# Six weight tiles side by side behind each full-width norm, with PSUM banks dealt from a table

## The chip, the cores and the metric

The kernel runs as one program on one core of a Trainium2 chip. Its time is the device time of one execution in microseconds (us); the number compared is the median over several executions. Five engines work side by side: TensorE (PE) multiplies matrices, VectorE (DVE) and ScalarE (ACT) do elementwise work, GpSimd (POOL) adds and multiplies in the background, and SyncE (SP) issues the transfers (DMA) from main memory (HBM).

## The reference, cut to what matters

The kernel computes a decoder trunk of two layers on 272 tokens (16 meta tokens and 256 inputs) with 1024 features:

```python
for layer in range(DEPTH):                        # DEPTH = 2
    h = rms_norm(r, norm_mix_pre[layer])
    proj = h @ w_in[layer]
    (q_lat, kv_lat, k_pe, dq, dk, dv, g_a, g_b) = jnp.split(proj, SPLIT_POINTS, axis=-1)
    ... # two attention branches: MLA on rms_norm(q_lat), rms_norm(kv_lat); differential attention on dq, dk, dv
    mix = (sigmoid(g_a) * out_a + sigmoid(g_b) * out_b) @ w_out[layer]
    r = r + rms_norm(mix, norm_mix_post[layer])
    h = rms_norm(r, norm_ffn_pre[layer])
    gu = h @ w_gate_up[layer]
    ff = (silu(gu[..., :D_FF]) * gu[..., D_FF:]) @ w_down[layer]
    r = r + rms_norm(ff, norm_ffn_post[layer])
return r[:, N_META:N_META + s, :]
```

## The kernel before

Features lie on the 128 partitions, tokens along the free axis, so the residual and the normed activations are 8 chunks of 128 x 272. In layer 1 most work leaves the 16 meta tokens out and is 256 wide. Every number that goes into a matrix product is split into a high and a low part (`w_hi` and `w_lo` for weights, `h_hi` and `h_lo` for activations), and a product is three matmuls: high by high, high by low, low by high.

**Weights** arrive in slots of 128 x 1024. SP loads a slot into `w_raw` (4 buffers), ACT rounds it to `w_hi` (8 buffers, line 344), and DVE subtracts to get `w_lo` (line 700). Each engine's program says by hand when it handles which slot: DVE is 6 slots ahead of the tile that it is evacuating, ACT 7. A raw buffer is loaded again when DVE has made the low part of the slot in it; a `w_hi` buffer is written again when PE is done with the slot.

**Tiles.** A tile is 128 output features: with 8 chunks, 24 matmuls into one PSUM bank. The function `tile` (lines 1119 to 1126) does them one tile at a time, in the calls that the trace shows at lines 1115 to 1117. Tile number t goes to bank t mod 4, and `bank_free` (line 1107) makes PE wait until tile t-4 has been evacuated by DVE. DVE counts evacuations in the one semaphore `tile_free`, in the order of its program. Banks 4 to 7 belong to attention, and bank 7 also to the norms (their sums and their spread factors).

**Names of tiles**, in PE's order within a layer: `lat` 0 to 5 (the two latents and the rope key), `dq` 0 to 3, `dk` 0 to 3, then in turns `uq` (short tiles of 9 matmuls), `dv`, and `ukv` (6 matmuls), then 16 `gate` tiles with attention between them, `oa`, `ob`, `out`, then 44 `gu` tiles (gate and up of the feed-forward part), then `down`.

**Behind a norm over all features** the next activations come chunk by chunk: DVE's `residual` (line 725) makes the residual, ACT its high part and its square, DVE the low part. So that PE has work while the chunks arrive, `first_tiles` (lines 1128 to 1152) takes several tiles side by side, chunk by chunk: four tiles of `gu` in each layer and four of `lat` in layer 1, two in two other places. The matmuls of `first_tiles` are lines 1145 (high part of the chunk) and 1149 (low part). At the last chunk PE first adds up the squares (line 1164), later it spreads the norm's factor over the partitions (line 1183) into bank 7. DVE copies the factor (`take`, line 713) and multiplies it in when it evacuates a tile: line 718 for most tiles, line 1053 for `gu`.

**What DVE does between evacuations** matters here. In `pair` (lines 1040 to 1057) it evacuates a `gu` tile, makes the low part of a slot, evacuates the next, and so on:

```python
if not first:
    split(s + AHEAD, i, RING)
for k, buf in ((0, gbuf), (1, ubuf)):
    ...
    dve.tensor_tensor(buf[:, j % 2, t0:], ps[(t + k) % BANKS][:, t0:TOK], rstd_h[:, t0:], ALU.mult).then_inc(tile_free, 1)
    if k == 0:
        split(s + 1 + AHEAD, i, RING)
```

For `lat` it evacuates (line 718), makes the low part of a slot, and makes the low part of the latent (line 826), tile by tile. After the four `dq` tiles it takes the reciprocals of the latent norms (line 708), and PE spreads these factors inside the second `dk` tile (`latent_spreads`, line 1231).

The functions that the change touches, with the line numbers of the profile:

Of the kernel before, what the change touches and what calls it, by code (L numbers as in the profile page):

```python
# [23 lines left out]
P = 128  # L24
# [22 lines left out]
RING, RAW, AHEAD, BANKS = 8, 4, 6, 4  # L47
HI_AHEAD = AHEAD + 1
# [58 lines left out]
class Plan:  # L107
# [3 lines left out]
    def __init__(self):  # L111
# [16 lines left out]
        self.slots = len(self.slot_done)  # L128

# [18 lines left out]
def build_trunk(nc: bass.Bass, xT, weights, gains, lam_in, consts, gain_rows, out):  # L148
# [4 lines left out]
    with ctx:  # L153
# [113 lines left out]
        block = ctx.enter_context(nc.Block())  # L267

# [64 lines left out]
        def _(act):  # L333
# [75 lines left out]
            for l in range(DEPTH):  # L409
# [122 lines left out]
                def square_tile(K, t, m):  # L532
# [8 lines left out]
                    else:  # L541
                        act.wait_ge(pe_done, plan.tile_done[t])
                        square(K, m, ps[t % BANKS][:, t0:TOK], t0)
# [138 lines left out]
        def _(dve):  # L682
# [32 lines left out]
            def evac(t, dst, factor, rows=slice(0, P), t0=0):  # L715

                dve.wait_ge(pe_done, plan.tile_done[t])
                dve.tensor_tensor(dst, ps[t % BANKS][rows, t0:TOK], factor, ALU.mult).then_inc(tile_free, 1)  # L718
# [78 lines left out]
            for l in range(DEPTH):  # L797
# [41 lines left out]
                v = step(dve.tensor_tensor(b_t[64:96, 0, :], ps[t % BANKS][64:96, 0:TOK], rs_q[64:96, :], ALU.mult))  # L839
# [6 lines left out]
                for st, base_c in (("dq", 0), ("dk", 4)):  # L846
# [4 lines left out]
                    for i in range(4):  # L851
# [3 lines left out]
                        v = step(dve.tensor_tensor(b[:, i, c0:], ps[t % BANKS][:, c0:TOK], rs_d[:, c0:], ALU.mult))  # L855
# [15 lines left out]
                for st, i in TURNS:  # L871
# [15 lines left out]
                    else:  # L887
                        for j in (2 * i, 2 * i + 1):
                            t = TL("uq", j)
                            dve.wait_ge(pe_done, plan.tile_done[t])  # L890
                            if j < 2:

                                products = step(dve.tensor_tensor(rot["uq"][:, j, t0:], ps[t % BANKS][:, t0:TOK], rs_q[:, t0:], ALU.mult))
                                evac(t, q_rot[:, j, t0:], rc_q[:, t0:], t0=t0)
                            else:

                                h = 2 * j - 4
                                dve.tensor_tensor(q_t[0:NOPE, h, t0:], ps[t % BANKS][0:NOPE, t0:TOK], rstd_q[0:NOPE, t0:], ALU.mult)
# [123 lines left out]
                def to_y(K, t, m):  # L1022
# [4 lines left out]
                    dve.tensor_copy(y[:, m, t0:], ps[t % BANKS][:, t0:TOK]).then_inc(tile_free, 1)  # L1027
# [12 lines left out]
                def pair(j, i=None, first=False):  # L1040
# [7 lines left out]
                    for k, buf in ((0, gbuf), (1, ubuf)):  # L1048
# [4 lines left out]
                        dve.tensor_tensor(buf[:, j % 2, t0:], ps[(t + k) % BANKS][:, t0:TOK], rstd_h[:, t0:], ALU.mult).then_inc(tile_free, 1)  # L1053
# [14 lines left out]
                with dve.Fori(0, 5) as i:  # L1068
# [34 lines left out]
        def _(pe):  # L1103
# [3 lines left out]
            def bank_free(t, i=None, per=0):  # L1107
                if t >= BANKS:
                    pe.wait_ge(tile_free, t - BANKS + 1 + (0 if i is None else per * i))

            def block(t, n, at, width, hi, lo, t0, first, last):

                dst = ps[t % BANKS][0:width, t0:TOK]
# [5 lines left out]
            def tile(t, n, at, width, src, t0, i=None, per=0, inside=None):  # L1119

                bank_free(t, i, per)
                for k, (a, b) in enumerate(src):
                    if inside and k in inside:
                        inside[k]()
                    mm = block(t, n, at + k * width, width, a, b, t0, k == 0, k == len(src) - 1)
                mm.then_inc(pe_done, 1)

            def first_tiles(tiles, ready, before=None, spread_factors=None):
# [5 lines left out]
                bank_free(tiles[-1][0])  # L1134
                hi_sem, lo_sem, base = ready
                for k in range(KC):
# [4 lines left out]
                    for j, (t, n, src, t0) in enumerate(tiles):  # L1141
                        if spread_factors and k == KC - 1 and j == 2:
# [453 lines left out]
```

## Time and profile before

| what | value |
|---|---|
| median of 3 runs | 834.81 us (834.68 to 834.93) |
| the profiled execution's own time | 835.24 us |
| its span in the trace | 833.5 us |
| PE busy | 819.0 us, 98% of the span, 6453 matmuls |
| DVE busy | 595.0 us, 71% |
| ACT busy | 452.5 us, 54% |
| POOL busy | 122.8 us, 15% |
| chain that ended last | PE 82%, DVE 11%, ACT 2%, issue 2% |
| granted TensorE clock | 0.998 on average |

The profiled execution lies 0.43 us above the median. Busy time of PE is to be read with care: matmuls overlap, each is shown for some 0.29 us and the next starts 0.126 us after it, so PE can count as busy while it loses time. What tells the loss is the number of matmuls that started in a stretch, and the time from one start to the next.

### The profile page before, as it was taken

To read this page: it belongs to the slowest core of one execution; us is meant where nothing else is said; L and a number is where in the kernel's file an instruction comes from. 1 tells how busy PE (TensorE), PEld (TensorE's weight loads), DVE (VectorE), ACT (ScalarE), POOL (GpSimd) and SP (SyncE) were. 2 spreads that over 40 slices of the span, in tenths; PEclk is the share of its full clock that TensorE was granted. 3 is DMA by queue.
4 is the path that set the end of the run, shared out by engine and by line. 5 is a ranking of instruction groups with operands and counts; after the bars stand their busy time and mean duration, and the time that the engine had idled before them with its cause. 6 is when DMAs were issued, how large, how long until landed. Compare 5 with 4: busy or idle time off the path is not lost.

```text
span 833.5 us, 17173 instructions
## 1 busy us (share of the span) xinstructions
PE 819.0 (98%) x6453; PEld 792.7 (95%) x6453; DVE 595.0 (71%) x1000; ACT 452.5 (54%) x749; POOL 122.8 (15%) x125
## 2 busy tenths in 40 slices
PE   8999999999999999999999999999999999999997
PEld 8998999999999999999999999899999999999885
DVE  5899586669587676666668995876787976766432
ACT  6655555474565444445556546554765754554431
POOL 2122000003331111101112220000053111111000
PEclk9999999999999999999999999999999999999999
DMA  8656423235527555445652656233363565565621
GB/s 284 215 193 202 154 77 102 76 103 177 177 81 224 178 175 175 133 139 177 186 201 87 195 197 185 97 100 100 107 220 109 188 213 180 178 197 169 210 103 50
DMA packets 38744, 131.55 MB, mean 158 GB/s; under 512 B 4384, under 2 KB 4768, under 8 KB 38688
## 3 DMA queue, kind: packets, MB, share of 16 engines
q1 hardware_dynamic: 38688, 130.77, 49.3%
q8 instruction: 39, 0.64, 0.3%
q14 instruction: 17, 0.14, 0.1%
HBM read 129.70 MB, written 1.05 MB: 157 GB/s over the span
## 4 chain that ended last, share of the span: by engine, by line
PE 82%; DVE 11%; ACT 2%; issue 2%; DMA 1%; POOL 0%; SPq 0%; DVEq 0%; POOLq 0%; ACTq 0%
PE bank L1115 20%; PE bank L1117 20%; PE bank L1116 20%; DVE w_lo L700 4%; PE bank L1145 4%; PE bank L1467 2%; PE bank L1468 2%; PE bank L1466 2%; PE bank L1149 2%; PE bank L1340 2%; PE bank L1316 2%; PE bank L1164 1%; PE bank L1355 1%; ACT e_t L473 1%; DVE lat_lo L826 1%
## 5 line engine op out<-in xcount | busy, mean ns | idle before, releaser
L700 DVE TENSOR_TENSOR w_lo<-w_raw,w_hi 128x1024 fp32r<-128x1024 f32 x250 | 335.7, 1345 | 38.5 <-ACT w_hi L344 36.4
L1115 PE MATMUL bank<-h_hi,w_hi 128*128 128x272 f32 (+1 forms) x1232 | 358.3, 291 | 1.6 <-DVE lat L718 0.6
L1117 PE MATMUL bank<-h_hi,w_lo 128*128 128x272 f32 (+1 forms) x1232 | 352.6, 286 | 0.0
L1116 PE MATMUL bank<-h_lo,w_hi 128*128 128x272 f32 (+1 forms) x1232 | 351.8, 286 | 0.0
L344 ACT ACTIVATE w_hi<-w_raw 128x1024 fp32r<-128x1024 f32 x250 | 262.6, 1054 | 126.0 <-PE bank L1117 55.4
L1115 PEld LDWEIGHTS bank<-h_hi,w_hi 128*128 128x128 f32 x1232 | 232.6, 189 | 3.8 <-issue 2.0
L1117 PEld LDWEIGHTS bank<-h_hi,w_lo 128*128 128x128 f32 x1232 | 232.5, 189 | 0.0
L1116 PEld LDWEIGHTS bank<-h_lo,w_hi 128*128 128x128 f32 x1232 | 232.2, 188 | 0.0
L624 POOL TENSOR_TENSOR acc<-acc,sq 128x272 f32<-128x272 f32 (+1 forms) x48 | 47.8, 996 | 148.6 <-ACT sq L357 148.2
L669 POOL TENSOR_TENSOR pbuf<-sbuf,ubuf 128x272 f32<-128x272 f32 (+1 forms) x44 | 37.4, 850 | 209.8 <-DVE ubuf L1053 206.8
L1053 DVE TENSOR_TENSOR ubuf<-bank,rstd_h 128x272 f32<-128x272 f32 (+1 forms) x44 | 19.0, 431 | 48.2 <-PE bank L1117 48.2
L1115 PE MATMUL bank<-ff_hi,w_hi 128*128 128x272 f32 x176 | 50.7, 288 | 0.0
L1117 PE MATMUL bank<-ff_hi,w_lo 128*128 128x272 f32 x176 | 50.6, 288 | 0.0
L1116 PE MATMUL bank<-ff_lo,w_hi 128*128 128x272 f32 x176 | 50.6, 287 | 0.0
L573 ACT ACTIVATE sbuf<-gbuf 128x272 f32<-128x272 f32 (+1 forms) x44 | 18.7, 424 | 54.7 <-DVE gbuf L1053 54.7
L657 POOL TENSOR_TENSOR gates<-gates 128x272 f32<-128x272 f32 (+1 forms) x16 | 15.7, 1005 | 208.9 <-DVE gates L718 208.9
L473 ACT ACTIVATE e_t<-bank,small 128x272 f32<-128x272 f32 x64 | 27.0, 431 | 31.0 <-DVE small L917 31.0
L1145 PE MATMUL bank<-h_hi,w_hi 128*128 128x272 f32 (+1 forms) x144 | 38.0, 291 | 2.8 <-DVE w_lo L759 1.6
L1145 PE MATMUL bank<-h_hi,w_lo 128*128 128x272 f32 (+1 forms) x144 | 37.1, 284 | 0.0
L1467 PE MATMUL bank<-w_lo,ff_hi 128*128 128x512 f32 x88 | 34.7, 395 | 0.0
L1468 PE MATMUL bank<-w_hi,ff_lo 128*128 128x512 f32 x88 | 34.7, 394 | 0.0
L1466 PE MATMUL bank<-w_hi,ff_hi 128*128 128x512 f32 x88 | 34.6, 394 | 0.0
(211 smaller groups left out, 1250.4 us busy)
## 6 DMA issues: line engine op xcount, KB each, us to landing
w_raw<-weights SPq DMA_DIRECT2D x220, 512.0 KB, 3.8
w_raw<-weights SPq DMA_DIRECT2D x16, 384.0 KB, 3.2
w_raw<-weights SPq DMA_DIRECT2D x16, 320.0 KB, 2.9
resid<-x_t SPq DMA_DIRECT2D x4, 272.0 KB, 5.6
out_tokens<-o_tok SPq DMA_DIRECT2D x4, 256.0 KB, 2.0
cst<-consts SPq DMA_DIRECT2D x1, 544.0 KB, 5.0
gain_bc<-gain_rows SPq DMA_DIRECT2D x1, 512.0 KB, 4.4
y<-consts SPq DMA_DIRECT2D x1, 256.0 KB, 5.0
```

The lines of the kernel that those rows point to most:

```text
L344: act.activation(w_hi[:, n % RING, :], w_raw[:, n % RAW, :], ACT.Copy).then_inc(hi_ready, 1)
L473: last = act.activation(e_t[:, e, a:b], ps[bank][:, a:b], ACT.Exp, bias=mx[u % 2][:, s + part:s + part + 1], scale=scale, accum_out=sm[u % ...
L624: pool.tensor_tensor(acc[:, K % 2, t0:], acc[:, K % 2, t0:], sq[:, plan.sq_place[K, c], t0:], ALU.add).then_inc(sq_added, 1)
L669: pool.tensor_tensor(pbuf[:, j % 2, t0:], sbuf_[:, j % 2, t0:], ubuf[:, j % 2, t0:], ALU.mult).then_inc(ff_prod, 1)
L700: dve.tensor_tensor(w_lo[:, n % RING, :], w_raw[:, n % RAW, :], w_hi[:, n % RING, :].bitcast(f32), ALU.subtract).then_inc(lo_ready, 1)
L1115: pe.matmul(dst, wh, hi, start=first, stop=False)
L1116: pe.matmul(dst, wh, lo, start=False, stop=False)
L1117: return pe.matmul(dst, wl, hi, start=False, stop=last)
L1145: pe.matmul(ps[t % BANKS][:, t0:TOK], w[:, n % RING, k * P:(k + 1) * P], src[k][0], start=k == 0 and q == 0, stop=False)
L1466: pe.matmul(dst, x_hi, wh, start=k == 0, stop=False)
L1467: pe.matmul(dst, x_hi, wl, start=False, stop=False)
L1468: return pe.matmul(dst, x_lo, wh, start=False, stop=k == FC - 1)
```

## The change

A constant `EXTRA = 2` is added, and three things change.

1. `first_tiles` takes six tiles instead of four behind the norm ahead of `gu` in both layers, and all six `lat` tiles in layer 1. The factor is spread after the third tile of the last chunk (it was after the second).
2. PSUM banks come from a table made at build time. `lat`, `dq`, `dk`, `uq`, `dv` and the first four `ukv` tiles use banks 0 to 5, each tile the bank whose last tile is the oldest; the others use banks 0 to 3 by the same rule. `gu` tiles 0 to 5 take banks 0 to 5, and `gu` tile i from 6 on takes bank i mod 4. PE waits for the tile that the table names as the bank's last.
3. The `gu` loops of PE and DVE have their first round written out, since its banks differ.

The diff, cut to its core:

```diff
+EXTRA = 2
...
+        self.bank, self.before = [], []
+        last = {}
+        for t, (l, name) in enumerate(self.name_of):
+            i = t - self.tile[l, name, 0]
+            if name == "gu":
+                b = i if i < BANKS + EXTRA else i % BANKS
+            else:
+                wide = name in ("lat", "dq", "dk", "uq", "dv") or name == "ukv" and i < MLA_HEADS // 2
+                b = min(range(BANKS + EXTRA if wide else BANKS), key=lambda b: last.get(b, -1))
+            self.bank.append(b)
+            self.before.append(last.get(b))
+            last[b] = t
...
-                pair(1)
-                with dve.Fori(0, 5) as i:
+                pair(1)
+                for j in range(2, 6):
+                    pair(j)
+                with dve.Fori(1, 5) as i:
...
             def bank_free(t, i=None, per=0):
-                if t >= BANKS:
-                    pe.wait_ge(tile_free, t - BANKS + 1 + (0 if i is None else per * i))
+                if i is not None:
+                    pe.wait_ge(tile_free, t - BANKS + 1 + per * i)
+                elif plan.before[t] is not None:
+                    pe.wait_ge(tile_free, plan.before[t] + 1)
...
-                        if spread_factors and k == KC - 1 and j == 2:
+                        if spread_factors and k == KC - 1 and j == 3:
...
-                    first_tiles([(TL("lat") + q, S("lat") + q, *((late, t0) if q < QC else (full, 0))) for q in range(BANKS)],
+                    first_tiles([(TL("lat") + q, S("lat") + q, *((late, t0) if q < QC else (full, 0)), P if q < 5 else HW) for q in range(6)],
...
-                first_tiles([(gt + q, g0 + q, late, t0) for q in range(BANKS)], (h_hi, h_lo, KC * (2 * l + 1)),
+                first_tiles([(gt + q, g0 + q, late, t0, P) for q in range(BANKS + EXTRA)], (h_hi, h_lo, KC * (2 * l + 1)),
                             {KC - 1: lambda: norm_sums(K0 + PRE_FFN, 7, t0)}, lambda: norm_spread(K0 + PRE_FFN, 7, t0))
-                with pe.Fori(0, 5) as i:
+                for j in range(BANKS + EXTRA, 4 + RING):
+                    slot_ready(g0 + j)
+                    tile(gt + j, g0 + j, 0, P, late, t0)
+                with pe.Fori(1, 5) as i:
```

What the change does to the order of instructions is shown at three places. Names of banks carry their numbers; `h_hi_53` is the high part of the activations, `w_hi_50` and `w_lo_51` the two parts of the weights.

PE in layer 0, before: the end of the last chunk of `first_tiles` for `gu`, and the tile after it.

```order
L1183 MATMUL bank7<-cst_64,small_68 128x128 x2
L1145 MATMUL bank2<-h_hi_53,w_hi_50 128x272
L1145 MATMUL bank2<-h_hi_53,w_lo_51 128x272
L1145 MATMUL bank3<-h_hi_53,w_hi_50 128x272
L1145 MATMUL bank3<-h_hi_53,w_lo_51 128x272
L1149 MATMUL bank0<-h_lo_54,w_hi_50 128x272 [waits h_lo_ready]
L1149 MATMUL bank1<-h_lo_54,w_hi_50 128x272
L1149 MATMUL bank2<-h_lo_54,w_hi_50 128x272
L1149 MATMUL bank3<-h_lo_54,w_hi_50 128x272
...
L1115 MATMUL bank0<-h_hi_53,w_hi_50 128x272 [waits tile_free]
```

The same place in the changed kernel:

```order
L1205 MATMUL bank7<-cst_64,small_68 128x128 x2
...
L1171 MATMUL bank0<-h_lo_54,w_hi_50 128x272 [waits h_lo_ready]
L1171 MATMUL bank1<-h_lo_54,w_hi_50 128x272
L1171 MATMUL bank2<-h_lo_54,w_hi_50 128x272
L1171 MATMUL bank3<-h_lo_54,w_hi_50 128x272
L1171 MATMUL bank4<-h_lo_54,w_hi_50 128x272
L1171 MATMUL bank5<-h_lo_54,w_hi_50 128x272
L1137 MATMUL bank2<-h_hi_53,w_hi_50 128x272 [waits tile_free,lo_ready]
```

The first tile behind the group was `gu` tile 4 in bank 0, which waits for the evacuation of tile 0; it is now `gu` tile 6 in bank 2, which waits for the evacuation of tile 2, the third in DVE's order.

DVE in layer 0, changed kernel, from the copy of the factor on:

```order
L731 COPY rstd_h_56<-bank7 128x272 [waits norm_bc]
L1071 TENSOR_TENSOR gbuf_93<-bank0,rstd_h_56 128x272 [waits pe_done,norm_ready]
L718 TENSOR_TENSOR w_lo_51<-w_raw_49,w_hi_50 128x1024 [waits hi_ready]
L1071 TENSOR_TENSOR ubuf_94<-bank1,rstd_h_56 128x272 [waits pe_done]
L718 TENSOR_TENSOR w_lo_51<-w_raw_49,w_hi_50 128x1024 [waits hi_ready]
L1071 TENSOR_TENSOR gbuf_93<-bank2,rstd_h_56 128x272 [waits pe_done]
L718 TENSOR_TENSOR w_lo_51<-w_raw_49,w_hi_50 128x1024 [waits hi_ready]
L1071 TENSOR_TENSOR ubuf_94<-bank3,rstd_h_56 128x272 [waits pe_done]
```

DVE's order here is as before (only line numbers differ): two low parts of weight slots stand between the first evacuation and the third.

PE in layer 1, changed kernel, the end of the six `lat` tiles and the first `dq` tile:

```order
L1171 MATMUL bank4<-h_lo_54,w_hi_50 128x256 [waits h_lo_ready]
L1171 MATMUL bank5<-h_lo_54,w_hi_50 128x256
L1171 MATMUL bank0<-h_lo_54,w_hi_50 128x256
L1171 MATMUL bank1<-h_lo_54,w_hi_50 128x272
L1171 MATMUL bank2<-h_lo_54,w_hi_50 128x272
L1171 MATMUL bank3<-h_lo_54,w_hi_50 96x272
L1137 MATMUL bank4<-h_hi_53,w_hi_50 128x256 [waits tile_free,lo_ready]
```

The 48 matmuls of `lat` tiles 4 and 5, which stood behind the group of four, are now inside it; the first `dq` tile takes the bank of `lat` tile 0.

## Rows read from the trace of the kernel before

**Rows 1.** Windows: stretch, us, busy (starts) of PE, PEld, DVE, ACT, POOL; clock, DMA, GB/s.
```profile
24.50:82.40 57.90, 55.96 (x437) 54.74 (x436) 56.58 (x100) 35.89 (x46) 13.24 (x8) 1.00 0.61 201
265.00:365.00 100.00, 100.00 (x795) 100.00 (x794) 66.99 (x83) 47.34 (x66) 13.92 (x17) 1.00 0.51 161
449.00:503.00 54.00, 52.81 (x427) 52.34 (x427) 51.84 (x86) 31.44 (x42) 13.08 (x8) 1.00 0.60 188
660.00:760.00 100.00, 100.00 (x848) 100.00 (x846) 71.94 (x92) 52.03 (x74) 14.54 (x19) 1.00 0.62 195
```

**Rows 2.** Timeline, PE, layer 0 behind the norm: start, duration, instruction, idle before.
```profile
228.36 0.36 PE L1145 MATMUL bank<-h_hi,w_hi 128*128 128x272 f32 x1 [0.43 <-ACT h_hi L372]
...
239.24 0.72 PE L1164 MATMUL bank<-small,acc 128*128 128x1 f32 x6
...
242.97 0.39 PE L1115 MATMUL bank<-h_hi,w_hi 128*128 128x272 f32 x1 [0.24 <-DVE gbuf L1053]
```

**Rows 3.** Timeline, DVE, the first three evacuations of that stretch.
```profile
242.47 0.44 DVE L1053 TENSOR_TENSOR gbuf<-bank,rstd_h 128x272 f32<-128x272 f32 x1 [0.26 <-PE bank L1149]
242.83 1.21 DVE L700 TENSOR_TENSOR w_lo<-w_raw,w_hi 128x1024 fp32r<-128x1024 f32 x1
243.96 0.43 DVE L1053 TENSOR_TENSOR ubuf<-bank,rstd_h 128x272 f32<-128x272 f32 x1
244.60 1.23 DVE L700 TENSOR_TENSOR w_lo<-w_raw,w_hi 128x1024 fp32r<-128x1024 f32 x1 [0.21 <-ACT w_hi L344]
245.75 0.43 DVE L1053 TENSOR_TENSOR gbuf<-bank,rstd_h 128x272 f32<-128x272 f32 x1
```

**Rows 4.** Timeline, PE and DVE, the same place in layer 1.
```profile
637.80 0.36 PE L1145 MATMUL bank<-h_hi,w_hi 128*128 128x256 f32 x1 [0.37 <-ACT h_hi L372]
...
651.26 0.39 PE L1115 MATMUL bank<-h_hi,w_hi 128*128 128x256 f32 x1 [0.22 <-DVE gbuf L1053]
...
650.78 0.42 DVE L1053 TENSOR_TENSOR gbuf<-bank,rstd_h 128x256 f32<-128x256 f32 x1 [0.22 <-PE bank L1149]
```

**Rows 5.** Timeline, PE, layer 1 from the first `lat` tile to the first `gate` tile.
```profile
434.81 0.35 PE L1145 MATMUL bank<-h_hi,w_hi 128*128 128x256 f32 x1 [0.43 <-ACT h_hi L372]
...
445.56 0.72 PE L1164 MATMUL bank<-small,acc 128*128 128x1 f32 x6
...
449.38 0.36 PE L1115 MATMUL bank<-h_hi,w_hi 128*128 128x272 f32 x1 [0.34 <-DVE lat L718]
...
473.22 0.71 PE L1183 MATMUL bank<-cst,small 128*128 128x128 f32 x5
...
506.51 0.28 PE L1115 MATMUL bank<-h_hi,w_hi 128*128 128x256 f32 x1
```

**Rows 6.** Timeline, DVE, the same stretch of layer 1.
```profile
448.81 0.42 DVE L718 TENSOR_TENSOR lat<-bank,rstd_h 128x256 f32<-128x256 f32 x1 [0.27 <-PE bank L1149]
...
471.51 0.23 DVE L708 RECIPROCAL small<-small 128x2 f32<-128x2 f32 x2
...
502.00 1.22 DVE L700 TENSOR_TENSOR w_lo<-w_raw,w_hi 128x1024 fp32r<-128x1024 f32 x1
503.70 0.44 DVE L718 TENSOR_TENSOR dv_t<-bank,rstd_h 128x272 f32<-128x272 f32 x1 [0.48 <-PE bank L1117]
```

**Rows 7.** Timeline, DVE and PE, layer 0, end of the tiles ahead of attention.
```profile
80.81 1.21 DVE L700 TENSOR_TENSOR w_lo<-w_raw,w_hi 128x1024 fp32r<-128x1024 f32 x1
82.50 0.44 DVE L718 TENSOR_TENSOR dv_t<-bank,rstd_h 128x272 f32<-128x272 f32 x1 [0.48 <-PE bank L1117]
...
85.31 0.29 PE L1115 MATMUL bank<-h_hi,w_hi 128*128 128x272 f32 x1
```

**Rows 8.** Windows, as rows 1: two neighbouring stretches of layer 0, one at its norm.
```profile
17.35:20.75 3.40, 2.98 (x24) 2.70 (x24) 2.35 (x3) 3.09 (x5) 0.52 (x1) 1.00 0.89 341
20.80:24.15 3.35, 3.35 (x17) 3.35 (x16) 1.32 (x3) 1.09 (x2) 0.00 (x0) 0.50 0.87 232
...
239.20:242.60 3.40, 3.40 (x29) 3.14 (x27) 1.43 (x4) 1.91 (x3) 0.00 (x0) 1.00 0.41 136
```

More of the change, by code:

```diff
@@ L267, in build_trunk, with bank_of @@
         block = ctx.enter_context(nc.Block())
+        def bank_of(t):
+            return plan.bank[t]
         def T0(l):
@@ L542, in square_tile @@
                         act.wait_ge(pe_done, plan.tile_done[t])
-                        square(K, m, ps[t % BANKS][:, t0:TOK], t0)
+                        square(K, m, ps[bank_of(t)][:, t0:TOK], t0)
                 def mix_split(m):
@@ L717, in evac @@
                 dve.wait_ge(pe_done, plan.tile_done[t])
-                dve.tensor_tensor(dst, ps[t % BANKS][rows, t0:TOK], factor, ALU.mult).then_inc(tile_free, 1)
+                dve.tensor_tensor(dst, ps[bank_of(t)][rows, t0:TOK], factor, ALU.mult).then_inc(tile_free, 1)
             def lo_part(b, c, g, l, t0):
@@ L1026, in to_y @@
                         dve.wait_ge(sq_ready, plan.sq0[K] + m + 1)
[L1027 removed]
+                    dve.tensor_copy(y[:, m, t0:], ps[bank_of(t)][:, t0:TOK]).then_inc(tile_free, 1)
                 for m in range(KC):
@@ L1107, in bank_free, with block @@
             def bank_free(t, i=None, per=0):
-                if t >= BANKS:
-                    pe.wait_ge(tile_free, t - BANKS + 1 + (0 if i is None else per * i))
-            def block(t, n, at, width, hi, lo, t0, first, last):
-                dst = ps[t % BANKS][0:width, t0:TOK]
+                if i is not None:
+                    pe.wait_ge(tile_free, t - BANKS + 1 + per * i)
+                elif plan.before[t] is not None:
+                    pe.wait_ge(tile_free, plan.before[t] + 1)
+            def block(t, n, at, width, hi, lo, t0, first, last, ahead=0):
+                dst = ps[bank_of(t + ahead)][0:width, t0:TOK]
                 wh, wl = (w[:, n % RING, at:at + width] for w in (w_hi, w_lo))
@@ L1124, in tile @@
                         inside[k]()
-                    mm = block(t, n, at + k * width, width, a, b, t0, k == 0, k == len(src) - 1)
+                    mm = block(t, n, at + k * width, width, a, b, t0, k == 0, k == len(src) - 1, ahead=0 if i is None else per)
                 mm.then_inc(pe_done, 1)
@@ L1133, in first_tiles @@
                     slot_ready(tiles[-1][1])
-                bank_free(tiles[-1][0])
+                bank_free(max((t for t, *_ in tiles), key=lambda t: -1 if plan.before[t] is None else plan.before[t]))
                 hi_sem, lo_sem, base = ready
@@ L1212, in _ @@
                 if l == 0:
-                    first_tiles([(TL("lat") + q, S("lat") + q, late, t0) for q in range(2)], (h_hi, h_lo, 0),
+                    first_tiles([(TL("lat") + q, S("lat") + q, late, t0, P) for q in range(2)], (h_hi, h_lo, 0),
                                 {0: lambda: pe.wait_ge(quarter_lo, 1), 2: lambda: pe.wait_ge(quarter_lo, 2),
@@ L1223, in _ @@
                 else:
-                    first_tiles([(TL("lat") + q, S("lat") + q, *((late, t0) if q < QC else (full, 0))) for q in range(BANKS)],
+                    first_tiles([(TL("lat") + q, S("lat") + q, *((late, t0) if q < QC else (full, 0)), P if q < 5 else HW) for q in range(6)],
                                 (h_hi, h_lo, KC * 2 * l), {KC - 1: lambda: norm_sums(K0 + PRE_MIX, 7, 0)},
                                 lambda: norm_spread(K0 + PRE_MIX, 7, 0))
-                for i in range(4, 6):
+                for i in range(4, 6) if l == 0 else ():
                     slot_ready(S("lat") + i)
@@ L1388, in two_half_tiles @@
                     slot_ready(S(st))
+                    bank_free(TL(st))
                     bank_free(TL(st) + 1)
@@ L1419, in _ @@
                     tile(TL("ob") + m, S("ob") + m // 2, (m % 2) * 4 * P, P, src, t0)
-                first_tiles([(TL("out") + q, S("out") + q, late, t0) for q in range(2)], (mix_hi, mix_lo, KC * l))
+                first_tiles([(TL("out") + q, S("out") + q, late, t0, P) for q in range(2)], (mix_hi, mix_lo, KC * l))
                 for m in range(2, KC):
```

18 lines of the change are left out of this document (9 added, 9 removed).

## The prediction

> **What bounds the kernel now.** I read the windows first, because they show whether PE loses time that its busy share hides. In an undisturbed stretch with 272 columns PE starts 795 matmuls in 100 us, one every 0.126 us; with 256 columns 848, one every 0.118 us [rows 1]. These are PE's full paces, and the `gu` stretches run at them: PE is the bound there, and every us that PE is held is a us of the kernel. In the 57.9 us ahead of attention in layer 0, PE starts 437, worth 437 x 0.1258 = 55.0 us, so it loses 2.9 us, and DVE is busy for 56.6 of the 57.9. In layer 1 (449 to 503) DVE is busy for 51.8 of 54 [rows 1]. So ahead of attention DVE is as full as PE, and PE waits for its evacuations. That is what to see first: PE's lead over DVE matters there, and any delay of DVE is not made up there.
>
> Next I read the timeline at the norms, where the group of four stands. In layer 0 PE starts on the group at 228.36 and on the sums at 239.24: 10.88 us for 7 x 12 = 84 matmuls, worth 10.57 [rows 2]. So four tiles already fill the time in which the chunks arrive: only 0.3 us is lost. In layer 1 the same stretch takes 10.75 us [rows 5] for 63 matmuls of 256 columns and 21 of 272, worth 10.07: 0.7 us. The wait behind the group shows 0.2 to 0.3 us idle [rows 2, 4, 5], for one evacuation.
>
> **Part 1: `gu`, six tiles side by side.** Two tiles more are 8 chunks x 6 = 48 matmuls inside the group. They were to be done anyway, so PE gains no more than the holes, 0.3 us a layer. But the sums, and with them the factor, come behind them. The first evacuation in layer 0 stood at 242.47 [rows 3]; now 46 of the 48 matmuls precede it (two belong to tiles 4 and 5 behind tile 0's last one), so it stands 46 x 0.1258 = 5.8 us later, less 0.3 for the holes: 247.95. PE ends the group some 0.3 us after that, at 248.2. Then comes the new wait: `gu` tile 6 takes bank 2 and so needs the third evacuation. Behind the first DVE has a low part (1.13 from start to next start), an evacuation, another low part, and the third evacuation: 3.28 us from first to third, 0.21 of it idle for ACT's high part of that slot [rows 3]. ACT makes that part as soon as it is through with its work on the first evacuation, as before, so the idle time may stay or go; I take 3.05 and keep 3.3 as the bound. From an evacuation's start to PE's start is 0.5 (242.47 to 242.97) [rows 2, 3]. Tile 6 starts at 247.95 + 3.05 + 0.5 = 251.5. Before, tile 6 followed tiles 4 and 5 at 242.97 + 48 x 0.1258 = 249.0, with 0.1 for the slower first matmul 249.1. PE loses **2.4 us** and stands idle for 3.3. From there on DVE is ahead again: one pair of `gu` costs PE 48 x 0.1258 = 6.0 us, DVE two evacuations, two low parts and one more operation of the size of an evacuation, some 3.4 to 4. Nothing later pays the 2.4 back.
>
> Layer 1: first evacuation at 650.78 + 46 x 0.1179 - 0.3 = 655.9, tile 6 at 655.9 + 3.05 + 0.5 = 659.4, against 651.26 + 48 x 0.1179 = 656.9 and 0.1 [rows 4]: again **2.4 us**.
>
> **Part 2: all `lat` tiles of layer 1.** The two tiles that go into the group have 272 columns: the first evacuation moves from 448.81 to 448.81 + 46 x 0.1258 - 0.7 = 453.9, 5.1 us later [rows 6]. PE starts `dq` 0.57 us after it (448.81 to 449.38 before), at 454.5; before, at 449.38 + 48 x 0.1258 = 455.4. PE is 0.9 us ahead, but DVE is 5.1 us behind, and DVE has only 54.0 - 51.8 = 2.2 us of idle time in that stretch [rows 1] in which to catch up; I take it that these are waits for engines that work on DVE's own results, so that they move along. Its reciprocals of the latent norms move from 471.51 to 476.6. PE would spread them at 473.22 - 0.9 = 472.3 [rows 5] and stands idle for some 4.5 us until 476.85. It then runs 3.6 us late. With two more banks it no longer meets the waits for evacuations that stood later in the stretch (PE idle 54.0 - 52.8 = 1.2 us in all [rows 1]), so it works off part of that. What holds in the end is DVE: its low part at 502.00 and so the evacuation of the last `dv` tile, which had waited 0.48 us for PE [rows 6], comes at 502.00 + 1.13 + 5.1 = 508.2. The last `ukv` tile needs that bank: 508.7, plus 6 x 0.126 = 0.75, and the first `gate` tile starts at 509.5. Before: 506.51 [rows 5]. Loss **3.0 us**. A `gate` tile costs PE 24 x 0.118 = 2.8 us and DVE a low part and an evacuation, some 1.5, attention's own work aside; so the delay is carried on, neither grown nor paid back.
>
> **Part 3: six banks ahead of attention in layer 0.** The group of two is unchanged, DVE keeps its pace, and PE may be six tiles ahead instead of four. Its 2.9 us of holes close until DVE itself is the bound: the last `dv` evacuation waited 0.48 us for PE; without that it starts when the low part before it ends, 80.81 + 1.13 = 81.95 instead of 82.50 [rows 7]. The last `ukv` tile then starts at 82.45 and the first `gate` tile at 83.2 instead of 85.31 [rows 7]: **gain 2.1 us**, between 0 (if DVE or ACT set the start of attention) and 2.9.
>
> **Part 4: the clock.** Between 20.8 and 24.15 the granted clock was 0.50, that is 1.2 instead of 2.4 GHz; PE started 17 matmuls in 3.35 us instead of 26.6, a loss of 1.2 us. In the stretch before it PE had started 24, half of them the one-column sums, with 0.4 us idle. At the norm 29 starts, 12 of them sums, without idle time, kept the full clock [rows 8]. A stretch with over 3 us of idle PE holds less than either. So I take it that the clock falls behind each of the three new waits: 1.2 us each behind the `gu` groups; in `lat`, where DVE is the bound anyway, 0.4 of it reaches the end. Bounds: nothing, and half of 3.4 us, 1.7, each. Sum **2.8 us**. The Trainium skill, "TensorE: Matmul & The Clock Gate" (section "Why this matters for your kernels"), says that idle gaps of PE between bursts of matmuls take the clock back to half; by it the sum is the one with this part, and a reader who doubts it takes the sum without.
>
> Written-out loop rounds, the spread after the third tile, and the table itself I price at nothing: PE runs long straight code elsewhere at full pace [rows 1], and between the sums and the spread there is now more work of PE, not less.
>
> **Sum:** 2.4 + 2.4 + 3.0 - 2.1 + 2.8 = +8.5 us on the profiled execution's 835.24, 843.7. That execution lies 0.4 above the median, so the median goes from 834.8 to **843.3**.
>
> **Rivals.**
> - *The clock holds at the `gu` waits* (they are little over 3 us, and the bound falls where it falls): 843.3 - 2.8 = 840.5; with one fall 841.7. For it: the norm stretch kept its clock with 12 sums in it [rows 8].
> - *The delay of `lat` is swallowed.* If the start of attention waited for something other than the last evacuations, the 3.4 us of part 2 would vanish: 839.9. Against it: PE's first `gate` starts right behind the last `ukv` [rows 5].
> - *The look-ahead pays, and the kernel is faster.* One mechanism: PE meets no new wait, so all holes go: 2.1 in layer 0, 1.2 in layer 1 [rows 1], 1.3 inside the three groups, and some 0.3 x 3 behind them [rows 2, 4, 5], 5.5 in all: 829.3. It decides at one point: the third evacuation would have to start at 247.7 to meet PE's 248.2, which needs the first one 3 us earlier or no low parts between. DVE's program order says otherwise [rows 3], and the factor cannot come before the sums. The Trainium skill, "Perfetto Trace Analysis" (section "Optimization Strategy"), reads the same gap repeating on the engine that should be saturated as a sign of too little PSUM for the next tile; by that rule the change would come out here. The trace agrees with it in layer 0's tiles ahead of attention, not at the norms.
>
> **How the numbers follow.** Forecast with all falls of the clock or all but one 0.60, the clock holding 0.22, the `lat` delay swallowed 0.10, faster 0.05, something near no change 0.03. The range must take in 840.5 and reach most of the `lat` rival; with part 3 at zero and the clock at its bounds the forecast goes to some 846. That makes 839.3 to 846.0. A difference under 0.2% (1.7 us) could not be told from none. Faster 0.05, same 0.03, slower 0.92.
>
> **What would show it.** In the changed kernel's timeline: `gu` tile 6 (line 1137, bank 2) idle for some 3 us, released by DVE's third evacuation, in both layers; a wait of 4 to 5 us of the spread inside the second `dk` tile of layer 1, released by DVE's reciprocal; the first `gate` tile near 83 in layer 0; a stretch at clock 0.5 behind each wait. Wrong: a first tile behind the group that starts at once, or a time under 838.

## The result, and the profile after

The changed kernel takes 846.19 us (median of 6 runs, 842.65 to 849.76), the kernel before 834.87 (6 runs beside them, 834.5 to 835.69): a ratio of 1.0132, 95% interval 1.011 to 1.0153. It is slower, as forecast, and the median is 0.2 us above the upper end of the forecast's range. The six runs lie further apart than those of before and go with the granted clock, from 842.65 at 0.994 to 849.76 at 0.984, and the profiled execution (848.60 us, span 846.8, clock 0.984) is one of the longer ones.

The windows of the changed kernel, beside [rows 1] (the columns are the same; the stretches of layer 1 lie later because the kernel does):

```profile
24.50:82.40 57.90, 55.00 (x427) 54.77 (x427) 54.69 (x99) 34.53 (x45) 13.38 (x8) 0.97 0.60 193
265.00:365.00 100.00, 100.00 (x795) 100.00 (x795) 67.27 (x83) 47.50 (x67) 14.99 (x17) 1.00 0.53 164
454.00:511.00 57.00, 52.54 (x418) 52.11 (x417) 50.88 (x86) 31.02 (x40) 13.10 (x8) 0.97 0.56 170
674.00:774.00 100.00, 100.00 (x847) 100.00 (x847) 71.57 (x91) 51.78 (x73) 14.44 (x18) 1.00 0.61 193
```

The long `gu` stretches run at the paces of before (795 and 847 starts in 100 us). What is lost is lost ahead of attention and at the groups: in 57.0 us of layer 1 PE starts 418 matmuls, fewer than before in 54.0.

The `gu` group of layer 0, PE's timeline and then DVE's (what answers to [rows 2, 3]), and PE's at the same place of layer 1 [rows 4]:

```profile
228.24 0.36 PE L1167 MATMUL bank<-h_hi,w_hi 128*128 128x272 f32 x1 [0.43 <-ACT h_hi L390]
...
247.33 0.90 PE L1171 MATMUL bank<-h_lo,w_hi 128*128 128x272 f32 x6
251.34 0.56 PE L1137 MATMUL bank<-h_hi,w_hi 128*128 128x272 f32 x1 [3.10 <-DVE gbuf L1071]
...
247.73 0.44 DVE L1071 TENSOR_TENSOR gbuf<-bank,rstd_h 128x272 f32<-128x272 f32 x1 [0.51 <-PE bank L1171]
248.09 1.22 DVE L718 TENSOR_TENSOR w_lo<-w_raw,w_hi 128x1024 fp32r<-128x1024 f32 x1
249.22 0.43 DVE L1071 TENSOR_TENSOR ubuf<-bank,rstd_h 128x272 f32<-128x272 f32 x1
249.61 1.23 DVE L718 TENSOR_TENSOR w_lo<-w_raw,w_hi 128x1024 fp32r<-128x1024 f32 x1
250.76 0.43 DVE L1071 TENSOR_TENSOR gbuf<-bank,rstd_h 128x272 f32<-128x272 f32 x1
...
667.74 0.55 PE L1137 MATMUL bank<-h_hi,w_hi 128*128 128x256 f32 x1 [3.18 <-DVE gbuf L1071]
```

Tile 6 starts at 251.34, 0.58 us after the start of DVE's third evacuation, and PE has stood idle for 3.1 us. Two evacuations and two low parts stand ahead of the evacuation that frees the bank PE wants.

Layer 1 from the first `lat` tile to the first `gate` tile, first PE, then DVE [rows 5, 6]:

```profile
439.65 0.35 PE L1167 MATMUL bank<-h_hi,w_hi 128*128 128x256 f32 x1 [0.43 <-ACT h_hi L390]
...
481.48 0.32 PE L1205 MATMUL bank<-cst,small 128*128 128x128 f32 x1 [4.36 <-DVE small L726]
...
514.89 0.28 PE L1137 MATMUL bank<-h_hi,w_hi 128*128 128x256 f32 x1
...
458.58 0.42 DVE L736 TENSOR_TENSOR lat<-bank,rstd_h 128x256 f32<-128x256 f32 x1 [0.53 <-PE bank L1171]
...
481.27 0.22 DVE L726 RECIPROCAL small<-small 128x2 f32<-128x2 f32 x2
```

The first evacuation comes 18.9 us after the group's start (458.58 - 439.65), against 14.0 before (448.81 - 434.81). The spread inside the second `dk` tile waits 4.36 us for DVE's reciprocals, and the first `gate` tile comes 75.2 us after the group's start, against 71.7.

Layer 0 has a wait of the same kind, which the forecast did not have. First the kernel before, ACT's weight ahead of the roots and PE's spread, which did not wait:

```profile
47.18 1.06 ACT L344 ACTIVATE w_hi<-w_raw 128x1024 fp32r<-128x1024 f32 x1 [2.87 <-DMA w_raw<-weights]
...
50.25 0.82 PE L1183 MATMUL bank<-cst,small 128*128 128x128 f32 x6
```

Then the changed kernel, PE, DVE and ACT there, and the first `gate` tile [rows 7]:

```profile
51.27 0.43 PE L1205 MATMUL bank<-cst,small 128*128 128x128 f32 x2 [2.90 <-DVE small L726]
...
51.04 0.33 DVE L726 RECIPROCAL small<-small 128x3 f32<-128x3 f32 x2 [1.29 <-ACT small L383]
...
48.37 1.06 ACT L362 ACTIVATE w_hi<-w_raw 128x1024 fp32r<-128x1024 f32 x1 [4.02 <-DMA w_raw<-weights]
49.45 1.28 ACT L383 ACT_TABLE_LOAD   x1
50.74 0.42 ACT L383 ACTIVATE small<-bank,small 128x3 f32<-128x3 f32 x2
...
85.20 0.29 PE L1137 MATMUL bank<-h_hi,w_hi 128*128 128x272 f32 x1
```

PE now arrives early, and waits 2.9 us for a chain that starts with a weight: ACT rounds a slot that arrived late (it stood 4.02 us for it, 2.87 before), then loads a table and takes the square roots of the norm, then DVE the reciprocals. The late weight goes with the execution and not with the change: of the nine experiments below that have the same code here, e2 alone shows as long a wait of ACT (4.10 us), the others 2.87 to 3.15.

Last, windows over the stretches at half clock, 1.2 GHz, in which PE started at most 27 matmuls in 6.8 us [rows 8]:

```profile
250.26:257.09 6.83, 5.75 (x25) 5.78 (x26) 6.83 (x10) 4.41 (x8) 2.16 (x3) 0.50 0.83 258
666.69:673.51 6.82, 5.77 (x27) 5.80 (x28) 6.82 (x11) 4.55 (x8) 2.23 (x3) 0.50 0.77 251
482.37:485.78 3.41, 3.41 (x17) 3.41 (x17) 3.41 (x5) 2.54 (x3) 2.79 (x1) 0.50 0.67 211
52.29:55.70 3.41, 3.41 (x17) 3.41 (x16) 3.41 (x5) 3.38 (x4) 2.80 (x1) 0.50 0.22 54
7.91:11.33 3.42, 3.10 (x13) 3.10 (x14) 3.14 (x7) 3.42 (x10) 0.76 (x1) 0.50 1.04 410
```

Each of the four waits has one behind it, and it lasts twice as long behind the `gu` groups. (The last row is at the program's start, where each traced kernel had one between 7.5 and 24.2 us, the kernel before too [rows 8].)

### The profile page after: what moved, and what is told of

It reads as the page before. It is cut to its first block, busy times and chain, and to the rows that moved or that the text cites. A ratio compares the mean times of both kernels' runs of the same rounds, so it can differ in the third digit from the quotient of the medians.

```text
span 846.8 us, 17099 instructions
## 1 busy us (share of the span) xinstructions
PE 821.7 (97%) x6453; PEld 798.9 (94%) x6453; DVE 593.8 (70%) x1000; ACT 451.4 (53%) x749; POOL 124.0 (15%) x125
## 4 chain that ended last, share of the span: by engine, by line
PE 87%; DVE 6%; ACT 3%; DMA 2%; issue 2%; POOL 0%; SPq 0%; DVEq 0%; POOLq 0%; ACTq 0%
PE bank L1137 21%; PE bank L1139 21%; PE bank L1138 21%; PE bank L1167 5%; PE bank L1493 2%; PE bank L1494 2%; PE bank L1492 2%; PE bank L1171 2%; DVE w_lo L718 2%; DMA w_raw<-weights 2%; PE bank L1362 2%; PE bank L1338 1%; PE bank L1186 1%; PE bank L1377 1%; ACT e_t L491 1%
## 5 line engine op out<-in xcount | busy, mean ns | idle before, releaser
L1138 PE MATMUL bank<-h_lo,w_hi 128*128 128x272 f32 (+1 forms) x1184 | 342.1, 289 | 0.0
L1137 PEld LDWEIGHTS bank<-h_hi,w_hi 128*128 128x128 f32 x1184 | 227.4, 192 | 7.9 <-DVE w_lo L718 6.6
L1139 PEld LDWEIGHTS bank<-h_hi,w_lo 128*128 128x128 f32 x1184 | 227.1, 192 | 0.0
L1138 PEld LDWEIGHTS bank<-h_lo,w_hi 128*128 128x128 f32 x1184 | 226.7, 191 | 0.0
L1167 PEld LDWEIGHTS bank<-h_hi,w_hi 128*128 128x128 f32 x192 | 36.6, 191 | 4.4 <-DVE w_lo L777 2.8
L1167 PEld LDWEIGHTS bank<-h_hi,w_lo 128*128 128x128 f32 x192 | 36.7, 191 | 0.0
```

The costliest lines, as they stand in the source:

```text
L1137: pe.matmul(dst, wh, hi, start=first, stop=False)
L1138: pe.matmul(dst, wh, lo, start=False, stop=False)
L1139: return pe.matmul(dst, wl, hi, start=False, stop=last)
L1167: pe.matmul(ps[bank_of(t)][0:width, t0:TOK], w[:, n % RING, k * width:(k + 1) * width], src[k][0], start=k == 0 and q == 0, stop=False)
```

## The experiments

The theory after the result: the loss is PE waiting behind the two wide groups, plus the slow clock that these waits bring; and the earlier tiles ahead of attention gain nothing, since layer 0 ends where it did. To read each kernel by its parts, this table cuts each profiled execution at four starts of PE: the last matmul on the latents of layer 0, the first `down` matmul of layer 0, the last matmul on the latents of layer 1, the last `down` matmul of layer 1. Columns two to five are the us from one mark to the next (the first from the span's start).

```
kernel          median   ratio to before (95%)       to lat. 0  to down 0  to lat. 1  to end
before          834.87                               85.18      278.96     142.24     321.27
changed         846.19   1.0132 (1.0110 to 1.0153)   85.08      283.92     145.77     326.24
e1_gu_oldest    835.75   1.0008 (0.9998 to 1.0017)   83.69      278.30     145.68     320.58
e2_gu_four      838.29   1.0038 (1.0022 to 1.0054)   84.42      279.00     145.82     321.34
e3_lat_four     838.83   1.0048 (1.0031 to 1.0066)   83.11      282.82     140.20     325.22
e4_banks_only   831.64   0.9955 (0.9938 to 0.9972)   83.42      278.97     140.19     321.40
e5_keep_clock   841.96   1.0083 (1.0067 to 1.0098)   83.51      281.35     146.72     323.73
e6_late_spread  843.80   1.0112 (1.0088 to 1.0136)   83.20      282.81     145.13     323.49
e7_combo        829.83   0.9948 (0.9934 to 0.9962)   83.09      278.30     140.20     320.66
e8_combo_late   831.52   0.9953 (0.9940 to 0.9967)   83.84      278.32     141.19     320.58
e9_lat_five     832.64   0.9976 (0.9965 to 0.9986)   84.29      278.29     142.47     320.52
e10_four_banks  835.09   1.0006 (0.9996 to 1.0015)   84.84      278.99     142.17     321.41
```

### Another bank for tile 6 (e1)

```diff
-                b = i if i < BANKS + EXTRA else i % BANKS
+                b = i if i < BANKS + EXTRA else (i - EXTRA) % BANKS
```

> Only the bank of the gate and up tiles from the seventh on is another: tile 6 takes the bank that the first evacuation frees, not the third. Theory (the wait of tile 6 behind three evacuations, and the clock falls that this wait triggers, make up most of the loss): the idle time ahead of tile 6 goes from about 3.3 us to under 0.5 us in both layers, the 1.2 GHz stretches behind it (6.8 us long in the changed kernel's trace) go with it, each layer gains 4 to 5 us, and the time is 836.5 to 838.5 us. Rival A (the clock falls by itself, whatever the wait): only the wait goes, 2.4 us a layer, 841.4 us, and the stretch at 1.2 GHz stays near 250 us. Rival B (the loss comes of the six-wide group or the written-out tiles themselves, not of the bank): the time stays at 845 to 847 us, with the wait moved to tile 7 or 8.

Measured 835.75 us: 10.4 less than the changed kernel, by that one line. PE's timeline of layer 0 at tile 6:

```profile
246.53 0.28 PE L1171 MATMUL bank<-h_lo,w_hi 128*128 128x272 f32 x1
246.90 0.36 PE L1137 MATMUL bank<-h_hi,w_hi 128*128 128x272 f32 x1
```

And its windows from there on, layer 0 and layer 1:

```profile
246.50:253.50 7.00, 6.92 (x55) 6.73 (x54) 7.00 (x10) 5.54 (x9) 2.18 (x2) 1.00 0.55 171
657.00:664.00 7.00, 6.93 (x59) 6.76 (x58) 6.92 (x9) 5.79 (x9) 2.58 (x2) 1.00 0.52 154
```

Tile 6 follows the group without a wait, and no stretch at half clock is left at either group. Both rivals fall. The gain is above the forecast of it. In the profiles the two `gu` parts are 5.6 and 5.7 us shorter than in the changed kernel, since six tiles side by side, once they wait for nothing, take 0.7 us less from latents to `down` than four did (278.30 and 278.96). That these 0.7 us are the holes inside and behind the group is likely, but not shown.

### Each wide group back to four, and both (e2, e3, e4)

```diff
-                b = i if i < BANKS + EXTRA else i % BANKS
+                b = i % BANKS
...
-                first_tiles([(gt + q, g0 + q, late, t0, P) for q in range(BANKS + EXTRA)], (h_hi, h_lo, KC * (2 * l + 1)),
+                first_tiles([(gt + q, g0 + q, late, t0, P) for q in range(BANKS)], (h_hi, h_lo, KC * (2 * l + 1)),
...
-                for j in range(BANKS + EXTRA, 4 + RING):
+                for j in range(BANKS, 4 + RING):
```

In e2, e3 and e4 the factor is spread in a group's middle, `j == len(tiles) // 2` instead of `j == 3`.

> The gate and up group is four wide again in both layers, banks in turn as in the kernel before; the six latent tiles side by side in layer 1 and the six banks ahead of attention stay. Theory (each part's loss stands alone): the gate and up loss of about 5 us a layer is gone, what is left over the kernel before is the latent group's 3.5 us: 838.3 us (837 to 839.5), with the spread's wait of 4.5 us in the second key tile of layer 1 unchanged. Rival (the losses are one: late evacuations carry from one stage to the next): under 836 us or over 841 us.

Measured 838.29: the theory's number. The two `gu` parts are back at 279.00 and 321.34, and the latent part of layer 1 stays at 145.82, with 4.32 us of wait at the spread. The parts are separate losses.

```diff
-                    first_tiles([(TL("lat") + q, S("lat") + q, *((late, t0) if q < QC else (full, 0)), P if q < 5 else HW) for q in range(6)],
+                    first_tiles([(TL("lat") + q, S("lat") + q, *((late, t0) if q < QC else (full, 0)), P) for q in range(BANKS)],
...
-                for i in range(4, 6) if l == 0 else ():
+                for i in range(4, 6):
```

> The latent group of layer 1 is four wide again with two tiles behind it; the six-wide gate and up group and the six banks ahead of attention stay. Theory (six latent tiles make VectorE begin its evacuations 5 us later, and the spread of the latent norm waits for it): the first evacuation of a latent tile in layer 1 is back to within 1 us of the kernel before, the spread's wait of 4.5 us in the second key tile is under 0.5 us, the stretch at 1.2 GHz behind it is gone, and the time falls by 3 to 4 us to 842.2 to 843.2 us. Rival (the six banks ahead of attention cause that wait, not the group's width): the wait stays over 2 us and the time stays within 1 us of 846.2 us.

Measured 838.83, 3.4 us under the low end. The spread's wait is gone, as the theory has it, but the latent part did not go back to 142.24: it is 140.20, 2 us better than before. The six latent tiles had hidden a gain that the six banks make in layer 1. Of the 7.4 us that this kernel gains on the changed one, 5.6 are in that part. The profiles differ by more, 9.6 us; the rest of it lies where the edit changes nothing (2.0 us in layer 0's tiles ahead of attention, and 1.1 and 1.0 in the `gu` parts, with shorter stretches at half clock), and so between executions.

> Both groups are four wide again; of the change only the bank table with six banks ahead of attention is left. Theory (the wide groups carry the whole loss; the gain of the earlier tiles ahead of attention is lost in layer 0 to the spread's wait for VectorE's reciprocals and ScalarE's roots, whose weights come no earlier): 834.0 to 835.2 us, no change against the kernel before, with a wait of 2 to 3 us in the second key tile of layer 0. Rival A (the six banks pay, as the prediction had it): the gate of layer 0 begins 2 us earlier, 831.5 to 833 us. Rival B (the table and the written-out first tiles cost by themselves): over 836.5 us.

This is both edits together. Measured 831.64, faster than before by 0.45%, an interval clear of no change. Rival A, the prediction's own reading of the banks, holds. The theory's reading of layer 0 falls: the spread there does wait, 1.74 us, and yet the part ends 1.8 us earlier than before (83.42 and 85.18):

```profile
50.23 0.87 PE L1205 MATMUL bank<-cst,small 128*128 128x128 f32 x6 [1.74 <-DVE small L726]
```

The windows of layer 1 show the gain there, first this kernel, then the one with four banks (e10, below), over 54 us from the same point of the program:

```profile
447.00:501.00 54.00, 54.00 (x443) 54.00 (x442) 51.81 (x86) 31.25 (x42) 13.09 (x8) 1.00 0.63 190
```
```profile
447.70:501.70 54.00, 52.81 (x427) 52.19 (x426) 51.52 (x87) 30.69 (x41) 13.07 (x8) 1.00 0.61 191
```

443 starts against 427: 16 matmuls more, 2.0 us at 0.126 each. PE is busy for all of the 54.00 us.

### The clock held through the wait (e5)

```diff
+                keep_clock(54)
                 for j in range(BANKS + EXTRA, 4 + RING):
```

> The changed kernel with 54 small bf16 matmuls of constants (keep_clock, as ahead of each norm) between the gate and up group and the wait for tile 6; they compute nothing that is used, and at some 55 ns each they end before the third evacuation does. Theory (the wait itself costs 2.4 us a layer, and the 1.2 GHz stretch behind it is a cost of its own, 1.5 to 2.5 us a layer): tile 6 starts when it did, but at full clock, the slow stretches near 250 and 667 us are gone, and the time is 841 to 843.2 us. Rival A (the wait is the whole loss, the stretch costs nothing the waits would not): 845.5 to 847 us. Rival B (the fall does not come of the idle time): the slow stretches stay, and the time is 846 us or more.

PE's timeline and windows, layer 0, behind the group (the first view ends at 249.4 us and so has 52 of the 54 small matmuls):

```profile
246.51 3.08 PE L1212 MATMUL bank<-identb 128*128 128x128 bf16 x52
...
249.77 0.36 PE L1137 MATMUL bank<-h_hi,w_hi 128*128 128x272 f32 x1
```
```profile
249.50:257.00 7.50, 7.43 (x61) 7.29 (x59) 7.50 (x10) 5.40 (x9) 2.04 (x3) 1.00 0.74 267
```

Measured 841.96, 4.2 less than the changed kernel. Tile 6 still starts 0.58 us after the start of the same evacuation, but the clock behind it is 1.00. Against four tiles (e4) the two parts cost 281.35 - 278.97 = 2.4 and 323.73 - 321.40 = 2.3 us: that is the wait alone. So the clock behind both groups cost 4.2 us by the medians, and 5.1 in the changed kernel's profiled execution (283.92 - 281.35 and 326.24 - 323.73). Rivals A and B fall.

### The spread of the latent norm, two tiles later (e6)

```diff
-  inside={6: latent_spreads} if (st, i) == ("dk", 1) else None
+  inside={6: latent_spreads} if (st, i) == ("dk", 3) else None
```

> The changed kernel with the spread of the latent norm's factors put into the fourth key tile instead of the second, in both layers (2 x 3.05 us later on TensorE). Theory (the spread's wait, 4.5 us in layer 1 and about 3 us in layer 0, is a matter of its place, and nothing else waits for late evacuations there): both waits go, with the slow stretches behind them, and the time is 837 to 840 us. Rival A (VectorE stays behind, and the next one to wait is a later tile or the first score of attention): the wait moves, and the time is 843 to 847 us. Rival B (what needs the spread factors is now late instead): slower than 847 us.

PE's timeline, layer 1, past the `dk` tiles:

```profile
488.40 0.38 PE L1137 MATMUL bank<-lat_hi,w_hi 128*128 128x256 f32 x1 [0.65 <-DVE dqk_t L736]
...
490.32 0.36 PE L1137 MATMUL bank<-h_hi,w_hi 128*128 128x272 f32 x1 [0.59 <-DVE dqk_t L736]
...
496.83 0.36 PE L1137 MATMUL bank<-h_hi,w_hi 128*128 128x272 f32 x1 [0.83 <-DVE dv_t L736]
```

Rival A holds: 843.80 us. The spread waits no more, and PE then waits tile after tile for banks that DVE, still late, frees: the latent part is 145.13, hardly less than 145.77, although no stretch at half clock is left in it. What is lost is DVE's time; the spread was only the first place where it showed.

### The versions that beat both (e7, e8), and how much each latent tile costs (e9)

e7 is e1's line with e3's edit, e8 adds e6's edit, and e9 is e7 with `range(BANKS + 1)` latent tiles side by side in layer 1 and one behind them.

> Six-wide gate and up group with tile 6 on the bank that the first evacuation frees, latent group of layer 1 four wide, six banks ahead of attention. Theory (the parts add: banks alone gave 831.6 us, and with the first evacuation's bank a gate and up group gained 0.7 us over the kernel before in its stretch, twice): 829.7 to 830.9 us. Rival (the wide group's gain is lost in the layer's other waits): 831.3 us or more.

Measured 829.83, ratio 0.9948 (0.9934 to 0.9962): the parts add, and this is the lowest median here, with six `gu` tiles side by side and four latent ones. Its interval overlaps e4's; the two `gu` parts, 0.7 us shorter each than in e4, are what tells them apart. PE at `gu` tile 6 of layer 0, DVE's first latent evacuation with the group's start, and the window of layer 1:

```profile
246.30 0.36 PE L1137 MATMUL bank<-h_hi,w_hi 128*128 128x272 f32 x1
...
432.05 0.36 PE L1167 MATMUL bank<-h_hi,w_hi 128*128 128x256 f32 x1 [0.43 <-ACT h_hi L390]
...
446.04 0.42 DVE L736 TENSOR_TENSOR lat<-bank,rstd_h 128x256 f32<-128x256 f32 x1 [0.26 <-PE bank L1171]
...
446.00:500.00 54.00, 54.00 (x443) 54.00 (x442) 51.79 (x86) 31.25 (x42) 13.10 (x8) 1.00 0.62 191
```

> As the combination of six-wide gate and up, first evacuation's bank and four latent tiles, with the spread of the latent norm put into the fourth key tile as well. Theory (the 1 to 3 us that the spread waits in layer 0 for VectorE's reciprocals is then off the path): 828 to 829.5 us, with no wait over 0.5 us in the key tiles of layer 0. Rival (what uses the spread factors is now late, or the 2 us come back as a wait behind it): 830 to 832 us.

Measured 831.52: the rival. The spread no longer waits in layer 0, but PE waits later, for a `uq` evacuation:

```profile
76.30 0.39 PE L1137 MATMUL bank<-lat_hi,w_hi 128*128 128x272 f32 x1 [0.91 <-DVE q_t L736]
```

The tiles ahead of attention end at 83.84 instead of 83.09, but DVE's reciprocals also came 0.7 us later in that execution (50.36 and 49.68), so the later spread neither gains nor loses there. In layer 1, where nothing had waited, it costs 1.0 us (141.19 and 140.20). The runs of e7 and e8 overlap, so that e8 is the slower of the two is not clear of the noise; it shows no gain.

> The combination (six-wide gate and up group on the bank of the first evacuation, six banks ahead of attention) with five latent tiles side by side in layer 1 instead of four; with six of them the spread waited 4.5 us, with four not at all. Theory (each latent tile in the group delays VectorE's first evacuation by its 23 to 24 matmuls, some 2.6 us, and VectorE has little slack to catch up): the first evacuation is some 2.6 us later than with four, the spread in the second key tile waits 1.5 to 2.3 us, and the time is 831.3 to 833 us. Rival (there is a threshold: the sixth tile alone does it): no wait, 829.3 to 830.4 us.

```profile
433.23 0.35 PE L1167 MATMUL bank<-h_hi,w_hi 128*128 128x256 f32 x1 [0.43 <-ACT h_hi L390]
...
472.41 0.43 PE L1205 MATMUL bank<-cst,small 128*128 128x128 f32 x2 [1.79 <-DVE small L726]
...
449.53 0.42 DVE L736 TENSOR_TENSOR lat<-bank,rstd_h 128x256 f32<-128x256 f32 x1 [0.52 <-PE bank L1171]
```

Measured 832.64, the theory. From the group's start to DVE's first evacuation it is 14.0 us with four tiles, 16.3 with five, 18.9 with six; PE's idle time at the spread is none, 1.79, 4.36; the latent part 140.20, 142.47, and 145.7 to 145.8 (changed, e1, e2; 146.7 in e5, where the half clock at the spread lasted 6.8 us instead of 3.4). There is no threshold: each tile costs.

### Four banks in the table (e10)

e10 is e4 with this line as well:

```diff
-                b = min(range(BANKS + EXTRA if wide else BANKS), key=lambda b: last.get(b, -1))
+                b = min(range(BANKS), key=lambda b: last.get(b, -1))
```

> As the kernel with the bank table alone, which gave 831.6 us, but the table uses four banks ahead of attention as the kernel before did; what is left of the change is its code: the table itself, the third to sixth gate and up tiles written out instead of looped. Theory (the six banks are the gain, of 2 us in layer 1 and 1 to 2 us in layer 0): 834.2 to 835.5 us, with the waits of 0.5 to 0.7 us for banks back in the latent part of layer 1. Rival (the written-out tiles are the gain): 831 to 832.5 us.

Measured 835.09, and [rows 1]'s 427 starts again. PE's timeline shows the last of the old waits back:

```profile
499.24 0.39 PE L1137 MATMUL bank<-lat_hi,w_hi 128*128 128x272 f32 x1 [0.53 <-DVE dv_t L736]
```

The table and the written-out tiles cost and gain nothing; the six banks are the gain of e4.

## Why the prediction was right, and where it was not

**Part 1, the wait of `gu` tile 6: right.** Forecast 251.5 with 3.3 us idle and 2.4 us lost a layer; measured 251.34, 3.10, and (e5) 2.4 and 2.3. Waiting for the third evacuation was the cause, not the six tiles: e1.

**Part 2, `lat` of layer 1: right in its sum.** DVE's first evacuation was to move by 5.1 us and moved by 4.9 (18.9 - 14.0). The idle time at the spread was to be 4.5 and was 4.36. The loss with the clock's share was to be 3.4 and is 3.4 to 3.6 (145.68 to 145.82 against 142.24). The sum has two halves that the forecast did not price apart: six tiles cost 5.5 us (145.7 against 140.20), and the six banks give 2.0 of it back. The clock's share was put at 0.4; e6, without a half clock there, is 0.6 shorter than the changed kernel, but its spread also stands elsewhere.

**Part 3, six banks in layer 0: the mechanism right, the size near, and lost in the profiled run.** Forecast gain 2.1 us; the profiled run of the changed kernel shows 0.1 (85.08 against 85.18). What failed in it is "DVE keeps its pace": DVE's reciprocals waited 1.29 us for ACT's roots, which waited for the late weight, and a stretch at half clock followed. In the other kernels with six banks DVE kept its pace (idle for at most 0.35 us there), but for e2 (1.36). The gain itself lies behind the spread and is much the same in all: from the spread's start to the last matmul on the latents it is 34.9 us with four banks (before: 85.18 - 50.25; e10), 33.2 with six (e4: 83.42 - 50.23; e1, e2, e3, e5, e7 and e9 alike), and 33.8 in the changed kernel, with the half clock. So the banks are worth 1.7 us. Ahead of the spread they bring nothing, since PE, being early, stands there for 0.8 to 3.1 us until the reciprocals are done. When these come sets where the part ends, between 83.09 and 85.08 with six banks. Why the weight came late in two of the executions is not shown.

**Part 4, the clock: too small, and the main error.** That the clock would fall behind each of the waits was right for this execution. The size was not: "a loss of 1.2 us" each, at most 1.7, takes one stretch of 3.4 us. Behind the `gu` groups it was two of these, 6.8 us; by e5 the clock cost 4.2 us there, where 2.4 were forecast and the bounds allowed 3.4. That is most of why 846.19 lies above 843.3: by the runs 4.7 for the waits (e5), 4.2 for the clock, 3.5 for the latents of layer 1 are 12.4, and the measured 11.3 leaves 1.1 for layer 0's gain, a remainder and not a measurement. The profiled execution alone has no such remainder: by the table the `gu` parts lose 4.96 and 4.97 us (4.7 of it the waits, by e5), the latents 3.5, and layer 0 gains 0.1. The upper end of the range was also drawn below the forecast's own worst case: with part 3 at zero and the clock at its bounds behind both `gu` groups it is 843.3 + 2.1 + 1.0 = 846.4, and 846.0 was given.

**What was priced at nothing: right, for another reason.** [rows 1] do not show straight code at full pace, since both full-pace stretches there are mostly the `gu` loops. That the table and the written-out rounds cost nothing is shown by e10.

**The rivals.** *The clock holds*: not in this kernel; e5, which makes it hold, comes to 841.96, near that rival's 840.5. *The delay of `lat` is swallowed*: no, the part is 3.5 us longer, and e6 shows that the delay moves on when the spread is moved. *The look-ahead pays*: not as written, since the third evacuation stood in its way, as the forecast said. Its price was 829.3. With the first evacuation's bank and four latent tiles the look-ahead does pay: e7 measures 829.83, near that price, though with another latent group than the one priced. The Trainium skill's rule in "Perfetto Trace Analysis" (section "Optimization Strategy"), that a repeating gap can mean too little PSUM, agrees with e4 and e10 for the tiles ahead of attention: two banks more gave PE 2 us back in layer 1.

## What to carry to other kernels

Ask of a wider group not only whether its tiles fit, but who waits for its first result: all tiles of the group now stand ahead of the factor, and the engine that evacuates starts later by each tile added (2.3 to 2.6 us here). It is harmless where that engine has slack behind the group, as at `gu`, and costs nearly the whole delay where it is as full as PE, as ahead of attention. And when a group is wider than the ring of banks behind it, let the next tile take the bank that is freed first: that one line was worth 10.4 us.

## What was not expected of the hardware

The same wait brought different stretches at half clock. PE stood for 3.1 to 3.2 us ahead of `gu` tile 6 in the changed kernel, in e3 and in e6. Behind it the clock was 0.50 for 6.8 us in both layers of the changed kernel, and for 3.4 us in both layers of e3 and in layer 0 of e6. In layer 1 of e6 it did not fall at all. Windows of e3, layer 0, over the fall and behind it, then of e6, layer 0 from tile 6's wait on, then layer 1:

```profile
249.90:253.60 3.70, 3.70 (x21) 3.70 (x20) 3.70 (x6) 2.88 (x6) 0.84 (x1) 0.58 0.82 266
253.60:257.00 3.40, 3.40 (x28) 3.40 (x28) 2.68 (x5) 2.13 (x3) 0.81 (x1) 0.96 0.89 277
```

```profile
246.00:249.40 3.40, 0.35 (x3) 0.13 (x2) 3.40 (x6) 2.54 (x4) 1.15 (x1) 0.99 0.24 34
249.40:253.00 3.60, 3.55 (x16) 3.58 (x17) 3.60 (x5) 2.97 (x5) 1.00 (x2) 0.53 0.87 287
661.00:664.30 3.30, 0.31 (x2) 0.34 (x3) 3.22 (x5) 2.38 (x4) 1.75 (x1) 1.00 0.30 89
664.30:668.00 3.70, 3.70 (x34) 3.70 (x33) 3.70 (x6) 2.79 (x6) 0.80 (x1) 1.00 0.84 275
```

In e6, 16 starts in 3.6 us behind the one wait, 34 in 3.7 behind the other. By the table, a `gu` part with the wait alone costs 2.1 to 2.4 us more than four tiles (e6's layer 1, e5), with a short fall 3.8 (e3), with a long one 4.8 to 5.0 (changed). So the clock's price of one such wait was 0 to 2.6 us from one execution to the next. The changed kernel's runs spread over 7 us, those of e7, which has no such wait, over 2.4. The clock is the likely reason: an estimate from the mean granted clock and the span puts the changed kernel's shortest run (0.994) at half clock for some 10 us and its longest (0.984) for some 27. Only one of its executions was traced, so where the others fell is not shown. The Trainium skill, "TensorE: Matmul & The Clock Gate" (section "Why this matters for your kernels"), warns of idle gaps between bursts; these waits agree with it in most places, and layer 1 of e6 shows that such a gap need not cost anything. Why one execution falls and another does not was not settled.
